# Differential attention in steps of three key tiles, and shorter seams between the stages of a decoder block

## The chip, the cores and the metric

One Trainium2 chip runs the kernel on all eight cores, each on one of the eight batch elements. The cores don't exchange anything. The time is that of the slowest core, in microseconds of the device. Engines are named as in the profile: PE is TensorE (matmuls; PEld its weight loads), ACT ScalarE, DVE VectorE, POOL GpSimd, SP the engine that only issues DMAs here.

## The reference

```python
u = rms_norm(h, attn_norm_g)
dq, dk, dv, nq, ... , ngate, mgate = split(u @ w_in)
# mixer A: differential attention, 4 heads with 2 components of 64, causal, SEQ = 4096
s = einsum('bqhcd,bkhcd->bhcqk', rope(dq), rope(dk)) * 64 ** -0.5
p = softmax(where(causal, s, -1e30))
y_a = rms_norm((p[:, :, 0] - lam * p[:, :, 1]) @ dv) * 0.2 ... @ w_branch_a
# mixer B: sparse attention, 8 heads in 2 groups: compressed keys, the top 16 blocks
# of 64 keys by compressed importance, and a window of 512
y_b = (g0 * o_c + g1 * o_s + g2 * o_w) @ w_branch_b
h = h + (sigmoid(mg0) * y_a + sigmoid(mg1) * y_b) @ w_out
h = h + swiglu(rms_norm(h, ffn_norm_g))
y = rms_norm(h, final_norm_g)
```

The model width is 1024, the FFN width 2816, 4096 tokens per core. (The factor on y_a is 1 - lambda_init, of which 0.8 stands in the kernel.)

## The kernel before

Each engine has its own instruction stream, written out by hand. Semaphores order the streams, so the order of the code within an engine is the order of its work, and a wait holds up all behind it on that engine. `build_program` runs five stages in a row on each engine: `front_diff_stage` (projections, then differential attention), `nsa_proj_stage`, `compress_stage`, `nsa_att_stage` (sparse attention with the merge of both mixers interleaved), `ffn_stage`. The scores and sums live in PSUM, eight banks of 512 f32 columns; `bk(i)` is a bank, `pr(i)` a pair.

**Projections.** x comes in 32 tiles of 128 tokens. ACT sums the squares (L532), POOL makes the factor (L309, L311), DVE norms (L592). The first eight tiles are transposed by PE (L432), the others by DMA. A *unit* is one tile times one third of the weights (8 matmuls, L467). DVE applies rope (L627 to L631), POOL adds (L332), ACT copies the values (L560). The roped q and k are transposed by PE (L446) or by DMA from SP's queue (L409). The weight thirds are issued on POOL's queue at loop positions -2 and 5; SP loads x tile 0, three constants, x tile 1, and then tiles 2 and 3 behind waits.

**Differential attention.** Queries are taken in 16 chunks of 256 rows; chunk `ch` has 2 x ch + 2 key tiles of 128. For each of four heads the chunks run in the order 15, 0, 14, 1, ... A step is two key tiles: 544 steps. Per step PE does scores for two tiles and both components (four matmuls of 64 rows and 256 columns, L492; the components use the upper and the lower half of the rows, so that pairs run at once), into one of three pairs of banks; ACT takes the exponential of 1024 columns (768 in a chunk's last step; L576) into one of eight buffers; DVE masks the diagonal tiles (L673); PE multiplies with the values, 16 matmuls of 129 columns in two steps' time (L520), into banks 4 and 5, one for each component. `diff_plan` batches two steps: scores, then the value matmuls of earlier steps. At a chunk's end DVE copies both value banks in one piece (L668) and then does the post-processing (L681 to L700), with POOL's factor (L359, L361) in between. The first scores wait until all tiles are transposed and all projections are copied out.

**Sparse attention and merge.** `nsa_steps` lays out slots: in each PE does the scores of one step (L1535, L1539, L1544) and the value matmuls of earlier steps (L1566), then `merge_plan` fills it with pieces of the merge: gates (L1584), branch products (L1598), output projection (L1615). ACT takes 744 exponentials (L1638), POOL and DVE mask (L1387, L1695), DVE reads out each finished value bank (L1655 to L1672), and a bank is only used again after that. For chunks C >= 2 DVE picks the top 16 blocks in eight units in eight slots in a row (L1711 to L1717); a DMA transposes the result; then DVE copies it eight times in one slot (L1688). After each output tile DVE adds x (L1733), squares (L1737) and, a tile later, norms (L1677). x has three buffers, and SP loads the fourth tile of a group after a store. The merge of the last group (G = 7) starts only after the branch output has been transposed by PE (L1523) and copied by DVE (L1699).

**FFN.** Gate and up (L1847), ACT silu (L1866), down (L1859). Per output tile DVE adds (L1888), squares (L1892) and norms (L1873); POOL makes the factor (L1808, L1810) and issues the store (L1812) on its queue. The program ends with a drain on each engine (L2015).

## Time and profile before

| | |
|---|---|
| median of the runs | 2863.18 us (2860.42 to 2863.27) |
| profiled execution | 2859.76 us |
| span of its slowest core (4) | 2858.2 us |
| spans of the eight cores | 2838.8 to 2858.2 us |
| mean granted TensorE clock | 0.989 to 0.992 |
| PE, ACT, DVE, POOL busy | 94%, 55%, 45%, 23% |

All rows are of the slowest core. Times count from its first instruction. A matmul's record lasts longer than the array is occupied, since matmuls are pipelined, so starts say more than durations. The stages on this core: projections until 216, differential attention 221 to 711, sparse projections and compression until 876, sparse attention until 1856, rest of the merge until 1923, FFN until 2838.

### The profile page before, as it was taken

The numbers are of one execution on the slowest core, as the hardware profiler recorded it, in microseconds if no ns is written. First come the engines' busy times: TensorE is split into PE (matmuls) and PEld (weight loads), VectorE is DVE, ScalarE is ACT, GpSimd is POOL, SyncE is SP. The second block draws the span as 40 slices with busy tenths as digits, with TensorE's granted clock in tenths as the row PEclk, the third lists the DMA queues.
The fourth block names the chain that finished last, engine by engine and source line by source line (L and its number), as shares of the span: only waits on it lengthen the run. The fifth ranks groups of instructions, "written<-read, shape, count | busy, mean of one in ns | idle before, by whom it ended". The sixth has DMA issues, their size and how long they took to land.

```text
span 2858.2 us, 60247 instructions; the slowest of 8 cores (2838.8 to 2858.2 us)
## 1 busy us (share of the span) xinstructions
PE 2689.4 (94%) x22358; PEld 1465.9 (51%) x22358; DVE 1290.0 (45%) x3365; ACT 1559.6 (55%) x1994; POOL 646.0 (23%) x998
## 2 busy tenths in 40 slices
PE   5998999999998899999999999999999999999997
PEld 3435666666555445555555555534444444444443
DVE  5783444444865576655544442352222222223222
ACT  4329999999567557778888899811011011010110
POOL 5661111111544433332323221110000000000000
PEclk9999999999999999999999999999999999999998
DMA  6987434130654563644523333368435345354341
GB/s 170 225 185 127 74 69 75 35 70 12 141 135 104 95 176 93 181 139 114 140 83 115 87 95 90 104 203 254 140 140 173 122 142 162 117 184 143 137 166 48
DMA packets 255355, 361.93 MB, mean 127 GB/s; under 512 B 186753, under 2 KB 189058, under 8 KB 250626
## 3 DMA queue, kind: packets, MB, share of 16 engines
q1 hardware_dynamic: 241714, 302.15, 36.3%
q0 software_dynamic: 13360, 55.94, 10.0%
q8 instruction: 188, 3.08, 0.5%
q14 instruction: 93, 0.76, 0.1%
HBM read 300.45 MB, written 82.31 MB: 134 GB/s over the span
## 4 chain that ended last, share of the span: by engine, by line
PE 69%; ACT 9%; issue 8%; DVE 6%; DMA 4%; SPq 2%; POOL 1%; DVEq 1%; ACTq 0%; POOLq 0%
PE pair L1847 20%; PE pair L1859 11%; ACT arena L576 8%; PE pair L1584 6%; PE pair L1544 6%; PE pair L1566 5%; PE pair L859 5%; PE pair L1598 3%; PE pair L1615 3%; PE pair L520 2%; PE pair L467 2%; PE pair L1539 2%; PE pair L492 1%; DMA arena<-arena 1%; DMA arena<-x 1%
## 5 line engine op out<-in xcount | busy, mean ns | idle before, releaser
L1638 ACT ACTIVATE arena<-pair 128x1024 bf16<-128x1024 f32 (+2 forms) x744 | 733.8, 1005 | 181.1 <-PE pair L1544 98.0
L1847 PE MATMUL pair<-arena 128*128 128x512 bf16 x2816 | 609.9, 379 | 2.2 <-DMA arena<-wgu_s 2.0
L1866 ACT ACTIVATE arena<-pair 128x512 f32<-128x512 f32 x176 | 105.1, 597 | 786.1 <-PE pair L1847 786.1
L576 ACT ACTIVATE arena<-pair 128x1024 bf16<-128x1024 f32 (+1 forms) x544 | 485.7, 1195 | 6.1 <-PE pair L492 6.0
L1847 PEld LDWEIGHTS pair<-arena 128*128 128x128 bf16 x2816 | 274.8, 98 | 335.9 <-issue 4.7
L1566 PEld LDWEIGHTS pair<-arena 128*128 128x128 bf16 x5808 | 274.2, 98 | 175.2 <-issue 51.4
L1566 PE MATMUL pair<-arena 128*128 128x65 bf16 (+1 forms) x5808 | 305.4, 196 | 32.3 <-DVE arena L1672 20.9
L1881 DVE TENSOR_TENSOR arena<-arena,pair 128x512 bf16<-128x512 f32 x176 | 121.1, 688 | 460.4 <-ACT arena L1866 460.4
L1544 PE MATMUL pair<-arena 128*128 128x512 bf16 (+3 forms) x1152 | 318.5, 363 | 2.4 <-ACT arena L1638 1.5
L1859 PE MATMUL pair<-arena 128*128 128x512 bf16 x1408 | 305.2, 379 | 0.0
L520 PE MATMUL pair<-arena 128*128 128x129 bf16 x4224 | 290.5, 221 | 4.8 <-DVE arena L668 4.0
L1584 PE MATMUL pair<-arena 128*128 128x512 bf16 x1024 | 285.9, 384 | 9.4 <-DVE arena L1699 4.9
L520 PEld LDWEIGHTS pair<-arena 128*128 128x128 bf16 x4224 | 243.5, 98 | 60.6 <-issue 60.3
L492 PE MATMUL pair<-arena 64*128 64x256 bf16 (+1 forms) x2176 | 191.7, 271 | 40.7 <-ACT arena L576 23.9
L1859 PEld LDWEIGHTS pair<-arena 128*128 128x128 bf16 x1408 | 137.7, 98 | 166.2
L1387 POOL TENSOR_TENSOR arena<-arena,tri_sb 128x128 bf16<-128x128 bf16 (+1 forms) x248 | 127.9, 516 | 410.6 <-ACT arena L1638 404.3
L467 PE MATMUL pair<-arena 128*128 128x512 bf16 x768 | 174.1, 385 | 7.1 <-DVE arena L631 6.9
L1544 PEld LDWEIGHTS pair<-arena 128*128 128x128 bf16 x1152 | 108.1, 98 | 126.5 <-issue 14.2
L1695 DVE TENSOR_TENSOR arena<-arena,tri_sb 128x256 bf16<-128x256 bf16 (+1 forms) x248 | 81.8, 332 | 164.9 <-ACT arena L1638 163.8
L1598 PE MATMUL pair<-arena 128*128 128x512 bf16 x512 | 144.9, 382 | 7.1 <-DVE arena L1723 4.6
L1808 POOL TENSOR_SCALAR arena<-arena 128x1 f32<-128x1 f32 x32 | 5.8, 182 | 631.5 <-DVE arena L1892 629.6
L1723 DVE SCALAR_TENSOR_TENSOR arena<-arena,pair 128x512 f32<-128x512 f32 x128 | 87.6, 685 | 120.7 <-PE pair L1598 119.5
(171 smaller groups left out, 2844.2 us busy)
## 6 DMA issues: line engine op xcount, KB each, us to landing
arena<-wgu_s SPq DMA_DIRECT2D x176, 512.0 KB, 4.6
arena<-wm_s SPq DMA_DIRECT2D x64, 768.0 KB, 4.6
arena<-x SPq DMA_DIRECT2D x64, 512.0 KB, 4.9
arena<-xTn_s SPq DMA_DIRECT2D x16, 1024.0 KB, 6.3
h_s<-arena SPq DMA_DIRECT2D x32, 512.0 KB, 4.3
arena<-h_s SPq DMA_DIRECT2D x32, 512.0 KB, 5.3
y<-arena POOLq DMA_DIRECT2D x32, 512.0 KB, 3.1
wgu_s<-w_gu POOLq DMA_DIRECT2D x22, 512.0 KB, 5.6
```

What stands on the lines that cost most here:

```text
L467: ins = h.matmul(bk(bank_of[n]), xg[(t // 4) % 2][:, k, (t % 4) * 128:(t % 4 + 1) * 128], W[:, i, k, :], start=k == 0, stop=k == 7, skip_g ...
L492: ins = h.matmul(B[:, 512 * s + o:512 * s + o + w], qkT[64 * s:64 * s + 64, 1, kt * 128:(kt + 1) * 128], qkT[64 * s:64 * s + 64, 0, q0:q0 ...
L520: ins = h.matmul(bk(4 + s)[:, 129 * qs:129 * qs + 129], pbuf[m % NP][:, 512 * s + o:512 * s + o + 128], dv_all[:, hd, 2 * p + kk, 0:129], ...
L576: h.activation(out=pbuf[n % NP].rearrange("p (s q) -> p s q", s=2)[:, :, 0:w], in_=src.rearrange("p (s q) -> p s q", s=2)[:, :, 0:w], func ...
L859: ins = h.matmul(bk(3 * b + bi)[:, 0:cn], xg[g % 2][:, k, (t % 4) * 128:(t % 4 + 1) * 128], Wn[:, k, c0:c0 + cn], start=k == 0, stop=k == ...
L1544: ins = h.matmul(out, KE[:, g, kt * 128:(kt + 1) * 128], Q[:, g, j, q0:q0 + w], start=True, stop=True, skip_group_check=True)
L1566: ins = h.matmul(bk(pt["bank"])[:, qs * cw:(qs + 1) * cw], PB[:, off + i * 128:off + (i + 1) * 128], V, start=first, stop=True, skip_group ...
L1584: ins = h.matmul(bk(6), wm[N % 2][:, 8 * y + k, :], xg[:, k, :], start=k == 0, stop=k == 7, skip_group_check=True)
L1598: ins = h.matmul(bk(7), wm[N % 2][:, 16 + 4 * y + k, :], (yag, ybT)[y][:, k, :], start=k == 0, stop=k == 3, skip_group_check=True)
L1638: h.activation(out=dst, in_=src, func=AF.Exp, scale=0.125)._wait_ge(qk_pe, s["e"] + 1).then_inc(ex_a, 1)
L1847: ins = h.matmul(bk(4 + 2 * (j % 2) + i), wr[J % 4][:, i, k, :], hT[G % 2][:, k, :], start=k == 0, stop=k == 7, skip_group_check=True)
L1859: ins = h.matmul(pr(t % 2)[:, 512 * n2:512 * n2 + 512], actT[:, j, qs * 128:(qs + 1) * 128], Wd[:, j, n2 * 512:(n2 + 1) * 512], start=j == ...
```

## The change

- `diff_plan` makes steps of three key tiles (the remainder of one or two tiles first): 384 steps. There are two score buffers of three banks (1536 columns, component 1 from column 768), six exponential buffers of 1536 columns, and the value banks 6 and 7. The third tile's scores wait for a count from PE's own first pair (`q0_pe`). Value matmuls are done two steps behind; a value bank is copied out and released by component.
- The chunk order begins 11, 4; the first scores wait only for the tiles of chunk 11 and for the copies of the banks that they write.
- The x loads 0 and 1 go first, 2 and 3 without waits; weight thirds 1 and 2 are issued at positions 1 and 6.
- Sparse attention: top-16 units every second slot; the eight copies in eight slots; the value matmuls that open a bank stand behind the slot's merge pieces; four x buffers; squares, norms and stores of h are moved to the next slots; the merge of group 6 ends, and that of group 7 begins, some slots earlier.
- The last output tile is done in two halves and stored from SP's queue.

```diff
 def diff_plan(order):
-    steps = [(hd, ch, p) for hd in range(4) for ch in order for p in range(ch + 1)]
...
+    for hd in range(4):
+        for ch in order:
+            t0, p = 0, 0
+            while t0 < 2 * ch + 2:
+                nt = (2 * ch + 2) % 3 if p == 0 and (2 * ch + 2) % 3 else 3
+                steps.append((hd, ch, p, t0, nt, t0 + nt == 2 * ch + 2))
+                t0 += nt
+                p += 1
+            cbatch[len(cbatch)] = len(steps) + 1
...
-    order = [x for i in range(NG) for x in (2 * NG - 1 - i, i)]
+    order = [11, 4] + [x for i in range(NG) for x in (2 * NG - 1 - i, i) if x not in (11, 4)]
...
-            if n == -2:
+            if n == 1:
                 h.dma_start(out=W[:, 1], in_=c.wdq_d[1]).then_inc(w_ld[1], 16)
-            if n == 5:
+            if n == 6:
                 h.dma_start(out=W[:, 2], in_=c.wdq_d[2]).then_inc(w_ld[2], 16)
...
     def sync(h):
-        h.dma_start(out=xt[0], in_=c.x_d[0:128, :]).then_inc(x_ld[0], 16)
+        for t in range(2):
+            h.dma_start(out=xt[t], in_=c.x_d[t * 128:(t + 1) * 128, :]).then_inc(x_ld[t], 16)
...
         for t in range(2, 4):
-            h.wait_ge(x_ld[t - 2], 16)
...
+        for b in range(ns + 2):
+            if b < ns:
+                hd, ch, p, t0, nt, last = steps[b]
+                if b >= 2:
+                    h.wait_ge(ex_a, b - 1)
+                elif b == 0:
+                    have_tiles(2 * ch + 1)
+                    h.wait_ge(rope_v, 3 * (len(ropes) - 3))
+                    h.wait_ge(dvc_a, NT - 2)
...
+                for kk in range(nt):
+                    kt = t0 + kk
+                    if kk == 2:
+                        threes += 1
+                        h.wait_ge(q0_pe, threes)
+                    q0, w = (256 * ch + 128, 128) if last and kk == nt - 1 else (256 * ch, 256)
                     for s in range(2):
+                        o = 1536 * (b % 2) + 768 * s + 256 * kk
+                        ins = h.matmul(c.ps[:, o:o + w], qkT[64 * s:64 * s + 64, 1, kt * 128:(kt + 1) * 128],
...
+                    if kk == 0 and nt == 3:
+                        ins.then_inc(q0_pe, 1)
                 ins.then_inc(qk_pe, 1)
...
+            m = b - 2
+            hd, ch, p, t0, nt, last = steps[m]
...
+            for s in range(2):
+                if p == 0 and k:
+                    h.wait_ge(ev_v, 2 * k - 1 + s)
+                if last:
+                    h.wait_ge(mask_v, 2 * k + 1 + s)
...
-                h.tensor_copy(out=ev[k % 3], in_=pr(2).rearrange("p (s q) -> p s q", s=2)[:, :, 0:258])._wait_ge(pv_pe, m + 1).then_inc(ev_v, 1)
+                for s in range(2):
+                    h.tensor_copy(out=ev[k % 3][:, s, :], in_=bk(6 + s)[:, 0:258])._wait_ge(pv_pe, 2 * m + 1 + s).then_inc(ev_v, 1)
...
-                    unit_at[at + 4 + i] = (key[0], i)
-                info[key[0]]["selT"] = at + 13
+                    unit_at[at + 4 + 2 * i] = (key[0], i)
+                info[key[0]]["selT"] = at + 21
...
+        opens = {pt["key"] for pt in pv_at[n] if pt["first"]} - {pt["key"] for pt in pv_at[n] if pt["last"]}
+        for pt in pv_at[n]:
+            pt["late"] = pt["key"] in opens
...
-            a, b = info[G]["yb1"] - 1, info[G + 1]["yb1"] + 1
+            a, b = info[G]["yb1"] - 1, info[G + 1]["yb1"] + 1 if G + 2 < NG else info["over"] - 2
...
-            a, b = info["tail"], info["tail"] + 42
+            a, b = info["over"] + 1, info["tail"] + 42
...
-    selq_at = {max(info[C]["selT"] + 6, info[C]["lastwin"] + 1): C for C in range(FULL, NG)}
+    selq_at = {max(info[C]["selT"] + 6, info[C]["lastwin"] + 1) + i: (C, i) for C in range(FULL, NG) for i in range(8)}
...
+            if t < NT - 1:
+                h.wait_ge(fin_v, t + 1)
+                h.dma_start(out=c.y_d[t * 128:(t + 1) * 128, :], in_=yo[t % 3]).then_inc(y_st[t % 3], 16)
...
+        t = NT - 1
+        for i in range(2):
+            h.wait_ge(fin_v, NT + i)
+            h.dma_start(out=c.y_d[t * 128:(t + 1) * 128, 512 * i:512 * i + 512], in_=yo[t % 3][:, 512 * i:512 * i + 512]).then_inc(last_st, 16)
+        h.wait_ge(last_st, 32)
```

## Rows read from the trace of the kernel before

**Rows 1.** The page, part 1: busy us, share of the span, instructions.
```profile
PE 2689.4 (94%) x22358; PEld 1465.9 (51%) x22358; DVE 1290.0 (45%) x3365; ACT 1559.6 (55%) x1994; POOL 646.0 (23%) x998
```
**Rows 2.** Windows: stretch, its length, then busy us (instructions) of PE, PEld, DVE, ACT, POOL; clock; DMA.
```profile
300.00:350.00 50.00, 46.00 (x664) 32.87 (x662) 25.23 (x109) 50.00 (x58) 9.14 (x19) 1.00 0.36 64
1400.00:1450.00 50.00, 47.38 (x481) 27.02 (x478) 28.45 (x71) 40.26 (x44) 16.29 (x23) 1.00 0.54 162
2000.00:2050.00 50.00, 50.00 (x234) 22.60 (x233) 17.05 (x20) 1.79 (x3) 4.83 (x11) 1.00 0.26 93
```
**Rows 3.** Timeline of ACT near 402: start, us, engine, line, operation, count.
```profile
401.83 2.02 ACT L576 ACTIVATE arena<-pair 128x768 bf16<-128x768 f32 x2
402.52 2.24 ACT L576 ACTIVATE arena<-pair 128x1024 bf16<-128x1024 f32 x2
403.43 2.25 ACT L576 ACTIVATE arena<-pair 128x1024 bf16<-128x1024 f32 x2
```
**Rows 4.** Timeline of PE, two stretches of the same stage.
```profile
226.31 0.61 PE L492 MATMUL pair<-arena 64*128 64x256 bf16 x8
226.85 1.09 PE L520 MATMUL pair<-arena 128*128 128x129 bf16 x16
227.87 0.61 PE L492 MATMUL pair<-arena 64*128 64x256 bf16 x8
228.41 1.09 PE L520 MATMUL pair<-arena 128*128 128x129 bf16 x16
229.44 0.86 PE L492 MATMUL pair<-arena 64*128 64x256 bf16 x8
...
405.82 0.39 PE L492 MATMUL pair<-arena 64*128 64x256 bf16 x4 [0.52 <-ACT arena L576]
```
**Rows 5.** Lines L492 (402 to 404 us) and L520: ns min/median/max, starts; groups, 221 to 709.
```profile
L492 PE MATMUL pair<-arena x14: 266/269/280, 401.8 to 404.0; 64*128 64x256 bf16 x14
...
L520 PE MATMUL pair<-arena x4224: 216/220/316, 223.2 to 710.7; 128*128 128x129 bf16 x192
...
L668 DVE COPY arena<-pair 128x516 f32<-128x516 f32 x63 | 43.8, 695 | 62.6 <-PE pair L520 62.6
L673 DVE TENSOR_TENSOR arena<-arena,tri_sb 128x256 bf16<-128x256 bf16 x126 | 31.0, 288 | 120.4 <-ACT arena L576 120.4
```
**Rows 6.** Timeline where the projections end and the differential attention begins.
```profile
215.85 0.58 ACT L560 CAST arena<-pair 128x512 bf16<-128x512 f32 x1 [4.59 <-PE pair L467]
216.45 1.28 ACT L569 ACT_TABLE_LOAD   x1
217.74 0.20 ACT L569 ACTIVATE arena<-arena 1x2 f32<-1x2 f32 x1
220.76 1.04 PE L492 MATMUL pair<-arena 64*128 64x256 bf16 x8 [4.95 <-DMA arena<-arena]
221.40 1.02 ACT L576 ACTIVATE arena<-pair 128x1024 bf16<-128x1024 f32 x1 [3.46 <-PE pair L492]
```
**Rows 7.** The chain in the first 60 us: start, us, what.
```profile
2.93 15.64 DMA arena<-x
...
28.72 6.65 DMA arena<-x
...
37.76 0.61 PE pair L432 x8
```
**Rows 8.** Waits of PE, 885 to 1850 us; then DVE's timeline in two places.
```profile
PE pair L1566 <- DVE arena L1672: 20.9, 21, 3.4
...
1331.88 0.23 DVE L1711 MAX8 arena<-arena 128x8 f32<-128x64 f32 x1
...
1546.22 2.63 DVE L1688 COPY arena<-angs 64x512 bf16<-64x512 bf16 x8
```
**Rows 9.** Timeline of PE where the merge of the last group begins; window 1850 to 1870.
```profile
1857.87 1.05 PE L1523 MATMUL pair<-ident_bf,arena 128*128 128x128 bf16 x16 [1.09 <-POOL arena L1410]
1863.85 3.57 PE L1584 MATMUL pair<-arena 128*128 128x512 bf16 x8 [4.92 <-DVE arena L1699]
1868.20 1.89 PE L1584 MATMUL pair<-arena 128*128 128x512 bf16 x8
...
1850.00:1870.00 20.00, 13.98 (x117) 7.09 (x115) 11.05 (x17) 4.98 (x6) 4.42 (x6) 0.83 0.46 171
```
**Rows 10.** The chain at the end; the drain; a DVE operation on half a tile.
```profile
2838.20 1.24 DVE arena L1888
...
L2015 POOLq DRAIN  x1: 8970/8970/8970, 2849.0 to 2849.0; - x1
...
L1723 DVE SCALAR_TENSOR_TENSOR arena<-arena,pair 128x512 f32<-128x512 f32 x128 | 87.6, 685 | 120.7 <-PE pair L1598 119.5
```

More of the change, by code:

```diff
@@ L263, in front_diff_stage @@
     k = -1
-    for n, (hd, ch, p) in enumerate(steps):
+    for n, (hd, ch, p, t0, nt, last) in enumerate(steps):
         if p == 0:
@@ L1173, in nsa_steps @@
         emit(lane, n)
+    info["over"] = len(slots)
     for i in range(6):
@@ L1289, in nsa_att_stage @@
     yag = cv.t(BF16, 4, 512)
-    xt = [cv.t(F32, D) for _ in range(3)]
+    xt = [cv.t(F32, D) for _ in range(4)]
     mT = cv.t(BF16, 8, 512)
@@ L1300, in nsa_att_stage @@
     g_ld = sem("mg_ld")
-    xt_ld = [sem(f"mxt_ld{i}") for i in range(3)]
+    xt_ld = [sem(f"mxt_ld{i}") for i in range(4)]
     gt_pe = sem("mgt_pe")
@@ L1311, in nsa_att_stage @@
     xs_v = sem("mxs_v")
-    h_st = [sem(f"mh_st{i}") for i in range(3)]
+    h_st = [sem(f"mh_st{i}") for i in range(4)]
     hn_st = [sem("mhn_st0"), sem("mhn_st1")]
@@ L1504, in tensor, with values @@
         started = set()
-        exw = 0
+        exw = [0]
+        def values(pt):
+            s = pt["st"]
+            br, g = s["br"], pt["g"]
+            PB = pbuf[s["e"] % NPB]
+            if exw[0] < s["e"] + 1:
+                h.wait_ge(ex_a, s["e"] + 1)
+                exw[0] = s["e"] + 1
+            if s["mp"] is not None:
+                h.wait_ge(mask_p, s["npm"])
+                h.wait_ge(mask_v, s["nvm"])
+            if pt["first"] and pt["free"] is not None:
+                h.wait_ge(rd_v, pt["free"] + 1)
+            first = pt["first"]
+            cw = 128 if br == CMP else 65
+            for (g_, kt, q0, w, off) in s["pieces"]:
+                if g_ != g:
+                    continue
+                V = vco[:, g, kt, :] if br == CMP else va[:, kt, (2 if br == WIN else 0) + g, 0:65]
+                for i in range(w // 128):
+                    qs = q0 // 128 + i
+                    ins = h.matmul(bk(pt["bank"])[:, qs * cw:(qs + 1) * cw], PB[:, off + i * 128:off + (i + 1) * 128], V,
+                                   start=first, stop=True, skip_group_check=True)
+                    first = False
+            if pt["last"]:
+                ins.then_inc(pv_pe, 1)
         for n in range(ns_all):
@@ L1546, in tensor @@
             for pt in pv_at.get(n, []):
-                s = pt["st"]
-                br, g = s["br"], pt["g"]
-                PB = pbuf[s["e"] % NPB]
-                if exw < s["e"] + 1:
-                    h.wait_ge(ex_a, s["e"] + 1)
-                    exw = s["e"] + 1
-                if s["mp"] is not None:
-                    h.wait_ge(mask_p, s["npm"])
-                    h.wait_ge(mask_v, s["nvm"])
-                if pt["first"] and pt["free"] is not None:
-                    h.wait_ge(rd_v, pt["free"] + 1)
-                first = pt["first"]
-                cw = 128 if br == CMP else 65
-                for (g_, kt, q0, w, off) in s["pieces"]:
-                    if g_ != g:
-                        continue
-                    V = vco[:, g, kt, :] if br == CMP else va[:, kt, (2 if br == WIN else 0) + g, 0:65]
-                    for i in range(w // 128):
-                        qs = q0 // 128 + i
-                        ins = h.matmul(bk(pt["bank"])[:, qs * cw:(qs + 1) * cw], PB[:, off + i * 128:off + (i + 1) * 128], V,
-                                       start=first, stop=True, skip_group_check=True)
-                        first = False
-                if pt["last"]:
-                    ins.then_inc(pv_pe, 1)
+                if not pt["late"]:
+                    values(pt)
             for kind, G, x, y, q, nq in fill.get(n, []):
@@ L1618, in tensor @@
                         ins.then_inc(wo_pe, 1)
+            for pt in pv_at.get(n, []):
+                if pt["late"]:
+                    values(pt)
     def scalar(h):
@@ L1883, in vector @@
                     fin(4 * G - 1)
-            for qs in range(4):
+            for qs in range(4 if G < NG - 1 else 3):
                 t = 4 * G + qs
```

270 lines of the change are left out of this document (131 added, 139 removed).

## The prediction

> **What bounds the kernel now.** I read the page's busy shares first [rows 1], then the windows [rows 2]. TensorE (PE) is over 90% busy nearly everywhere, so the question is where it is not the last to finish. Three regimes show. In the differential attention (221 to 711 us) ScalarE (ACT) is busy 50.0 of 50 us, so its exponentials set the pace. In the sparse attention (885 to 1850 us) PE leads with small gaps. In the FFN PE is busy 50.0 of 50. Then I read the waits of PE [rows 8] and the seams between stages in the timeline and the chain [rows 6, 7, 9, 10].
>
> The profiled execution took 2859.8 us (slowest core's span 2858.2, 1.6 outside it). The median of the runs is 2863.2, 3.4 more. I sum against the profiled one and add 3.4 at the end.
>
> **The score step, priced from the trace.** ACT starts one exponential of 2 x 384 columns at 401.83, the next at 402.52, the next at 403.43 [rows 3]: 0.69 us for 768 columns, 0.905 for 1024. The slope is 0.215 / 256 = 0.84 ns a column, the fixed part 0.05 us. So 1536 columns should take 0.905 + 2 x 0.215 = 1.33. The chunks have 2, 4, ... 32 key tiles, 272 per head. Before: 136 steps per head, 544 in all. After: the remainder step comes first, and there are 96 per head: 70 full steps of three tiles, 15 last ones of three (one half masked away), 6 of two (one of them a last one), 5 of one. ACT's sum before is 480 x 0.905 + 64 x 0.69 = 479 us; after 280 x 1.33 + 60 x 1.12 + 20 x 0.905 + 4 x 0.69 + 20 x 0.475 = 470 us. The columns stay, and only 160 x 0.05 = 8 us of fixed cost goes.
>
> The Trainium skill (Perfetto Trace Analysis, Optimizing Scalar/DVE Operations) puts the fixed cost of a ScalarE instruction reading PSUM at about 51 ns and says that larger operations help where the engine is saturated. By it the gain on ACT is also 8 us, and with ACT still the bound it leads to the time of the second rival below.
>
> Now PE. Where ACT has not yet caught up, PE repeats a batch of two steps (8 score matmuls, 16 value matmuls) every 1.56 us: 226.31, 227.87, 229.44 [rows 4]. The scores take 0.54 (four pairs 0.11 apart, then 0.2 to the first value matmul), the 16 values with the switch back 1.02, so 0.058 each and 0.10 for the switch. Against 2 x 0.905 = 1.81 for ACT, PE has 0.25 to spare. With three tiles and no new wait PE would need 0.43 + 12 x 0.058 + 0.10 = 1.22 a step against ACT's 1.33.
>
> But there is a new wait. A step's halves lie 768 columns apart in three banks, so the third tile of half 0 shares the middle bank with the first tile of half 1. PE waits on q0_pe, counted up by its own first pair, before the third pair. The Trainium skill (TensorEngine Tiling (Array Packing), Gotcha 1) says that row tiles must not access one PSUM bank at once and that software must see to it. That is this wait. Nothing in the trace before has PE waiting on its own matmul. The nearest rows: a score matmul lasts 0.27 to 0.28, and PE's wait for an exponential ends 0.14 after it (two exponentials from 403.43 end at 405.68, the score matmul starts at 405.82) [rows 3 to 5]. So the third pair starts 0.42 after the first instead of 0.23: 0.20 more. Bounds: nothing (if the counter were seen at once), and 0.30 more. I take 0.20. Queued behind the wait are the third pair, all value matmuls of the step before last, and through them ACT.
>
> PE per full step: third pair at 0.42, first value at 0.62, 12 values and switch 0.79: 1.415 us, above ACT's 1.33. **PE becomes the bound.** Last steps: 0.57 + 10 values 0.68 = 1.25. Two tiles: 0.32 + 0.56 = 0.88 (last one 0.71). One tile: 0.20 + 0.33 = 0.53. Sum: 280 x 1.415 + 60 x 1.25 + 20 x 0.88 + 4 x 0.71 + 20 x 0.53 = 502 us.
>
> Three buffers become two. Scores of step b now wait for the exponential of b-2. A 1024-column exponential lasts 1.33 from start to end, beyond its 0.905 slot (the one started at 403.43 ends at 402.52 + 2.24 = 404.76 [rows 3]); a 1536-column one should last 1.33 + 2 x 0.215 = 1.75. Loop: scores done 0.70 after their start, exponential to 2.49, next scores 2.63, for two steps: 1.32 each. That is under 1.415 and costs nothing, except after a one-tile step, where PE comes back 0.25 early: 20 x 0.25 = 5 us. The value bank's copy to SBUF (L668, 0.695 us [rows 5]) is split, so half of it, some 0.4, must fit behind the next scores (0.62). It does; the masks (0.29 each) likewise. For DVE being late now and then I add 3 us. Start: the first exponential to the third step's scores is 1.75 + 0.14 = 1.9, and the sum lacks two scores, 1.25. From first exponential to last value matmul: 1.9 + 502 - 1.25 + 5 + 3 = 510.6 us. Before it was 221.4 to 711.0 [rows 5, 6], 489.6. **So +21 us**, bounds -15 (wait free, ACT the bound: its sum of 470 and half of the 10 us that 489.6 lies above 479 now) and +55 (0.10 more on 340 steps).
>
> **Seam into this stage.** PE idles 4.95 us for the last transposes, and the first exponential starts at 221.40 [rows 6]. The new order begins with chunk 11, whose tiles are long there. Then the last value cast (215.85), the table load (216.45, 1.28 us) and the small exponential (217.74) are last: the first exponential at 217.95. **-3.4 us.** If the projections' last DVE copies come late, -2.
>
> **Start.** The chain has the second x tile landing 15.6 us after its issue and another 6.65 us wait for x; PE streams from 37.8 [rows 7]. Now x tiles 0 and 1 go first and two waits on SP's queue are gone. The second weight third is issued later on POOL's queue, past the sums of three tiles. Tile 6 (issued at 28.72, landed at 35.38) is issued when tile 2 is normed; tiles 1 and 2 land some 6 to 9 us earlier, so about 6 for the chain. The weight third, 2 MB, is needed eight units later and may be late by 1 to 4. I take **-5**, bounds -9 and +2.
>
> **Sparse attention.** The number of exponentials is unchanged, and the plan gains one empty slot (+1.1). PE waits 20.9 us in 21 pieces for a value bank that DVE has not read out [rows 8]. The pieces stand where DVE does eight top-16 units in eight slots (about 1.4 us each, L1711 to L1717) or eight copies in a row (2.63 us at 1546.2, behind a square and a norm) [rows 8]. The change spreads both and puts opening value matmuls behind the slot's merge matmuls. I take two thirds, **-13 net**, bounds -20 and 0. Other waits (the masks behind POOL's wait for transposes, the merge weights' DMA, 9 us) stay. The fourth x buffer takes a wait for a store out of SP's queue; nothing on PE hangs on it.
>
> **Seam at the last merge.** PE idles 1.1 and 4.9 us around the transposes at 1857.9, then runs eight matmuls in 3.57 us instead of 1.8 [rows 9], the granted clock being 0.83 over these 20 us. The last group's first gates and branch products (10 pairs, 4.3 us) now start before. Also the copy behind the transposes no longer queues behind two norms. **-6.5**, bounds -8 and -3.
>
> **End.** After the last matmul (2838.2): add, square, norm on whole tiles (1.24 each), a store on POOL's queue, whose landing POOL awaits; then its DRAIN takes 8.97 us from 2849.0 [rows 10]. After: halves (half the columns, 0.69 each by L1723 [rows 10]), POOL's sums done about 3 us after the last matmul, at 2841.3; the last store is SP's, so DRAIN starts then and ends at 2850.3; SP's store lands at about 2845 beside it. **-7.5**, bounds -8.5 and -5.
>
> Sum: 2859.8 - 5 - 3.4 + 21 - 13 - 6.5 - 7.5 = 2845.4, and with the 3.4 to the median: **2848.8 us**.
>
> **Rivals.** (1) *The round trip is dearer.* If the third pair starts 0.52 after the first, 0.10 later than I take, the stage grows by 34 us more: 2883. It decides from 0.06 more per step (340 x 0.06 = 20 us), above 2868.9. For it: nothing shows the wait itself. Against: both its parts are read, within 0.02. 0.13. (2) *ACT stays the bound.* If the wait is hidden, the stage is 36 us shorter than forecast: 2813. For it: PE has 0.11 us of slack a step without the wait, and the wait may cost less than its two parts. Against: the slack is half the price. 0.12. (3) *The gaps in the sparse attention do not close*, because the waits move to another readout or PE takes the next stall: up to 13 us more, 2858 to 2862. 0.20. Forecast: 0.55, own range 2836 to 2859.
>
> The range 2820 to 2866 leaves out most of the two outer rivals, 0.18 in all. Within 0.2% (5.7 us, about what runs of this kernel tell apart) is 2857.5 to 2868.9. Faster: 0.50 + 0.12 + 0.10 = 0.72. Same: 0.05 + 0.10 + 0.02 = 0.17. Slower: 0.11.
>
> **What would show it.** Full steps 1.41 us apart with ACT idle in each (0.08), the group of exponentials waiting for the score matmuls; third pairs 0.42 behind first ones; the stage about 510 us. ACT at 50.0 of 50 us would prove rival 2, steps of 1.5 us rival 1. First exponential near 213 (218 less the start's 5). PE's wait for the readout under 8 us. No gap over 2 us at the last merge; DRAIN starting 3 us after the last matmul. Wrong above all if the 0.20 is wrong: each 0.01 is 3.4 us.

## The result, and the profile after

The changed kernel takes 0.997 of the time before, 95% interval [0.9961, 0.9979]: 8.6 us less by the ratio, about 2854 us where before's median over the same 20 runs is 2862.65. The forecast was 2848.8 and faster by 14.4. (The changed kernel's plain median, 2884.28 us of 20 runs, is no guide: in half of its executions one die held a lower granted clock, and the ratio leaves such executions out for both kernels.) The profiled execution took 2849.47 us against 2859.76; its slowest core is again number 4, with a span of 2847.9 us, and the eight spans go from 2827.9 to 2847.9.

The page of the changed kernel, part 1, answers to [rows 1]; parts of the chain and of the costliest groups follow:

```profile
PE 2734.0 (96%) x22358; PEld 1473.7 (52%) x22358; DVE 1301.8 (46%) x3433; ACT 1568.1 (55%) x1834; POOL 631.3 (22%) x998
...
PE 84%; DMA 4%; issue 3%; DVE 3%; SPq 2%; ACT 2%; POOL 1%; DVEq 0%; POOLq 0%; ACTq 0%
PE ps L1878 20%; PE ps L1890 11%; PE ps L526 10%; PE ps L495 7%; PE ps L1604 7%; PE ps L1586 7%; PE ps L1542 5%; PE ps L867 5%; PE ps L1617 3%; PE ps L461 3%; PE ps L1634 2%; PE ps L1581 2%; DMA arena<-wm_s 1%; ACT arena L1660 1%; POOL arena L327 1%
```

ACT has 160 instructions fewer, as the steps went from 544 to 384. The scores (now L495) and values (L526) of the differential attention hold 17% of the chain, and its exponentials, now L582, are not among the first fifteen lines. That fits a bound that has moved there from ACT to PE, and the windows say the same beside [rows 2] (stretch, its length, busy us and instructions of PE, PEld, DVE, ACT, POOL; clock; DMA):

```profile
300.00:350.00 50.00, 48.47 (x622) 31.74 (x620) 23.88 (x106) 47.58 (x38) 8.57 (x18) 1.00 0.34 61
1400.00:1450.00 50.00, 48.46 (x500) 27.78 (x496) 30.21 (x72) 41.31 (x44) 16.68 (x28) 1.00 0.71 206
2000.00:2050.00 50.00, 50.00 (x234) 22.66 (x232) 17.38 (x20) 2.39 (x4) 5.45 (x12) 1.00 0.33 114
```

ACT was at 50.00 in the first stretch and is at 47.58. PE gained 1.08 in the second.

The time by stage, of core 4 of the profiled executions (from starts and ends of the stages' first and last matmuls and exponentials), and as the median over all eight cores, which takes most of the scatter between cores out. The compression counts with the sparse attention here:

| us | core 4: before, after, difference | eight cores: before, after, difference | forecast |
|---|---|---|---|
| end of the projections | 215.8, 212.8, -3.0 | 217.3, 210.9, -6.4 | -5 |
| from there to the first exponential | 5.6, 2.0, -3.6 | 5.4, 2.0, -3.4 | -3.4 |
| differential attention, first exponential to last value matmul | 489.6, 523.6, +34.0 | 488.0, 520.4, +32.4 | +21 |
| sparse projections, to their last matmul | 144.3, 144.4 | 144.3, 144.3 | 0 |
| compression and sparse attention, to the last exponential | 999.4, 974.1, -25.3 | 987.6, 969.0, -18.6 | -13 |
| last merge, to the first FFN matmul | 68.7, 62.0, -6.7 | 69.2, 62.3, -6.9 | -6.5 |
| FFN, to its last matmul | 914.8, 917.0, +2.2 | 915.0, 914.9 | 0 |
| last matmul to the end | 20.0, 12.0, -8.0 | 20.0, 12.0, -8.0 | -7.5 |

Two terms are off, in opposite directions (by the medians): the differential attention lost 11 us more than forecast, and the sparse attention gained 6 more.

**The step.** PE's timeline of the changed kernel, at the same moment as [rows 3] (start, us, engine, line, operation, count):

```profile
400.46 0.72 PE L495 MATMUL ps<-arena 64*128 64x256 bf16 x6
401.11 0.86 PE L526 MATMUL ps<-arena 128*128 128x129 bf16 x12
401.91 0.72 PE L495 MATMUL ps<-arena 64*128 64x256 bf16 x6
402.56 0.86 PE L526 MATMUL ps<-arena 128*128 128x129 bf16 x12
```

A step takes 401.91 - 400.46 = 1.45 us (forecast 1.415; the median of the full steps is 1.448). Six scores span 0.72, and one lasts 0.28, so the third pair starts 0.44 after the first. The new wait lies ahead of it. The first value matmul comes 0.65 after the first score, and the next score 0.80 after that. For ACT, the costliest form of its group (count, busy, mean ns, idle before it and who ended it), between 300 and 700 us:

```profile
L582 ACT ACTIVATE arena<-ps 128x1536 bf16<-128x1536 f32 x217 | 304.3, 1453 | 16.7 <-PE ps L495 16.1
```

ACT idled 16.7 us ahead of 217 full exponentials, 0.08 us each on average, where [rows 2] show an engine that never rests. The two value banks are now copied one at a time (L675, 422 ns each), where both together took 695 ns [rows 5].

**The start** (the chain: start, us, what). The second x tile's 15.64 us is gone from the chain. In its place stand a constant that DVE's angles need (`invf`) and, on this core, the second weight third, which PE found 2.1 us late:

```profile
2.92 15.56 DMA arena<-invf
...
32.69 14.72 DMA arena<-w_dqkv
```

**The seam into the differential attention**, beside [rows 6]:

```profile
212.72 1.39 PE L495 MATMUL ps<-arena 64*128 64x256 bf16 x12
212.83 0.59 ACT L566 CAST arena<-ps 128x512 bf16<-128x512 f32 x1 [4.59 <-PE ps L461]
213.43 1.28 ACT L575 ACT_TABLE_LOAD   x1
214.73 0.20 ACT L575 ACTIVATE arena<-arena 1x2 f32<-1x2 f32 x1
214.84 4.08 ACT L582 ACTIVATE arena<-ps 128x1536 bf16<-128x1536 f32 x3
```

Scores now run during the last cast. Cast, table load and small exponential end the wait for the first big one, as priced.

**Sparse attention.** PE's waits, 905 to 1856 us (us in total, times, the longest), beside [rows 8]:

```profile
PE ps L1604 <- DMA arena<-wm_s: 6.1, 3, 2.7
PE ps L1542 <- DVE arena L1694: 5.9, 12, 1.2
PE ps L1581 <- ACT arena L1660: 4.4, 12, 0.8
PE ps L1634 <- DVE arena L1755: 3.7, 4, 1.6
```

The wait for a value bank's readout (L1542 on L1694) fell from 20.9 to 5.9 us. It was forecast at "under 8".

**The last merge.** PE's timeline at the last transposes (L1565), beside [rows 9]:

```profile
1862.13 1.06 PE L1565 MATMUL ps<-ident_bf,arena 128*128 128x128 bf16 x16
1864.42 1.02 PE L1617 MATMUL ps<-arena 128*128 128x512 bf16 x4 [1.24 <-DVE arena L1713]
1865.28 1.89 PE L1604 MATMUL ps<-arena 128*128 128x512 bf16 x8
```

And the window there (columns as in [rows 2]):

```profile
1860.00:1880.00 20.00, 18.77 (x98) 8.29 (x96) 8.26 (x13) 3.84 (x7) 0.72 (x1) 1.00 0.44 154
```

Of gaps of 1.1 and 4.9 us, one of 1.24 is left. Eight gate matmuls take 1.89 us where the first eight took 3.57, and the granted clock of the window is 1.00 where it was 0.83.

**The end**, beside [rows 10]: first the chain, then the drains (count, ns min/median/max, first and last start).

```profile
2829.88 6.06 PE ps L1890 x28
2835.96 0.70 DVE arena L1935
```

```profile
L2064 POOLq DRAIN  x1: 9317/9317/9317, 2838.4 to 2838.4; - x1
...
L2064 SPq DRAIN  x1: 7/7/7, 2842.4 to 2842.4; - x1
```

POOL's DRAIN starts 2.5 us after the last matmul (2835.9) instead of 10.8, and lasts 9.32. SP, which now has the last store, is through at 2842.4, well inside it.

### The profile page after: what moved, and what is told of

The parts are those of the page before. It is cut to its first block, busy times and chain, and to the rows that moved or that the text cites. A ratio compares the mean times of both kernels' runs of the same rounds, so it can differ in the third digit from the quotient of the medians.

```text
span 2847.9 us, 60267 instructions; the slowest of 8 cores (2827.9 to 2847.9 us)
## 1 busy us (share of the span) xinstructions
PE 2734.0 (96%) x22358; PEld 1473.7 (52%) x22358; DVE 1301.8 (46%) x3433; ACT 1568.1 (55%) x1834; POOL 631.3 (22%) x998
## 3 DMA queue, kind: packets, MB, share of 16 engines
q0 software_dynamic: 13216, 55.42, 10.2%
## 4 chain that ended last, share of the span: by engine, by line
PE 84%; DMA 4%; issue 3%; DVE 3%; SPq 2%; ACT 2%; POOL 1%; DVEq 0%; POOLq 0%; ACTq 0%
PE ps L1878 20%; PE ps L1890 11%; PE ps L526 10%; PE ps L495 7%; PE ps L1604 7%; PE ps L1586 7%; PE ps L1542 5%; PE ps L867 5%; PE ps L1617 3%; PE ps L461 3%; PE ps L1634 2%; PE ps L1581 2%; DMA arena<-wm_s 1%; ACT arena L1660 1%; POOL arena L327 1%
## 5 line engine op out<-in xcount | busy, mean ns | idle before, releaser
L1660 ACT ACTIVATE arena<-ps 128x1024 bf16<-128x1024 f32 (+2 forms) x744 | 733.1, 1005 | 158.1 <-PE ps L1586 84.4
L1878 PE MATMUL ps<-arena 128*128 128x512 bf16 x2816 | 610.1, 379 | 4.2 <-DMA arena<-wgu_s 3.8
L1899 ACT ACTIVATE arena<-ps 128x512 f32<-128x512 f32 x176 | 105.1, 597 | 789.3 <-PE ps L1878 789.3
L582 ACT ACTIVATE arena<-ps 128x1536 bf16<-128x1536 f32 (+4 forms) x384 | 494.0, 1345 | 28.3 <-PE ps L495 27.4
L1878 PEld LDWEIGHTS ps<-arena 128*128 128x128 bf16 x2816 | 274.8, 98 | 338.1 <-issue 7.2
L1542 PEld LDWEIGHTS ps<-arena 128*128 128x128 bf16 x5808 | 277.6, 98 | 161.0 <-issue 22.2
L1914 DVE TENSOR_TENSOR arena<-arena,ps 128x512 bf16<-128x512 f32 x176 | 121.1, 688 | 462.0 <-ACT arena L1899 462.0
L1586 PE MATMUL ps<-arena 128*128 128x512 bf16 (+3 forms) x1152 | 316.4, 361 | 3.6 <-ACT arena L1660 2.2
L1542 PE MATMUL ps<-arena 128*128 128x65 bf16 (+1 forms) x5808 | 307.9, 195 | 12.3 <-DVE arena L1694 5.9
L526 PE MATMUL ps<-arena 128*128 128x129 bf16 x4224 | 310.6, 221 | 2.3 <-DVE arena L681 1.2
L1890 PE MATMUL ps<-arena 128*128 128x512 bf16 x1408 | 305.2, 379 | 0.0
L1604 PE MATMUL ps<-arena 128*128 128x512 bf16 x1024 | 281.4, 379 | 6.5 <-DMA arena<-wm_s 6.4
L526 PEld LDWEIGHTS ps<-arena 128*128 128x128 bf16 x4224 | 243.4, 98 | 48.5 <-issue 10.1
L495 PE MATMUL ps<-arena 64*128 64x256 bf16 (+1 forms) x2176 | 243.4, 272 | 17.7 <-issue 2.1
L1890 PEld LDWEIGHTS ps<-arena 128*128 128x128 bf16 x1408 | 137.6, 98 | 166.3
L461 PE MATMUL ps<-arena 128*128 128x512 bf16 x768 | 172.4, 382 | 10.8 <-DVE arena L637 8.3
L495 PEld LDWEIGHTS ps<-arena 64*128 64x128 bf16 x2176 | 86.8, 94 | 145.4 <-issue 105.2
L1586 PEld LDWEIGHTS ps<-arena 128*128 128x128 bf16 x1152 | 103.3, 97 | 112.2 <-issue 13.0
L1709 DVE TENSOR_TENSOR arena<-arena,tri_sb 128x256 bf16<-128x256 bf16 (+1 forms) x248 | 85.1, 346 | 158.9 <-ACT arena L1660 157.7
L1617 PE MATMUL ps<-arena 128*128 128x512 bf16 x512 | 143.9, 379 | 2.6 <-DMA arena<-arena 1.3
```

What stands on the lines that cost most here:

```text
L461: ins = h.matmul(bk(bank_of[n]), xg[(t // 4) % 2][:, k, (t % 4) * 128:(t % 4 + 1) * 128], W[:, i, k, :], start=k == 0, stop=k == 7, skip_g ...
L495: ins = h.matmul(c.ps[:, o:o + w], qkT[64 * s:64 * s + 64, 1, kt * 128:(kt + 1) * 128], qkT[64 * s:64 * s + 64, 0, q0:q0 + w], start=True, ...
L526: ins = h.matmul(bk(6 + s)[:, 129 * qs:129 * qs + 129], pbuf[m % NP][:, o:o + 128], dv_all[:, hd, t0 + kk, 0:129], start=(p == 0 and kk == ...
L582: h.activation(out=pbuf[n % NP].rearrange("p (s q) -> p s q", s=2)[:, :, 0:w], in_=src.rearrange("p (s q) -> p s q", s=2)[:, :, 0:w], func ...
L1542: ins = h.matmul(bk(pt["bank"])[:, qs * cw:(qs + 1) * cw], PB[:, off + i * 128:off + (i + 1) * 128], V, start=first, stop=True, skip_group ...
L1586: ins = h.matmul(out, KE[:, g, kt * 128:(kt + 1) * 128], Q[:, g, j, q0:q0 + w], start=True, stop=True, skip_group_check=True)
```

## The experiments

Ten kernels, each the changed kernel with one part altered. Stage times are medians over the eight cores of one profiled execution. The changed kernel's are 520.4 (differential attention), 969.0 (sparse attention, with the compression), 62.3 (last merge) and 12.0 (end). How far such a median scatters can be read from the sparse attention: the changed kernel and the six of experiments 1 to 4, 7 and 8 have it alike, and theirs go from 967.1 to 972.4 us.

### 1. The bank that two tiles share

```diff
-                    if kk == 2:
+                    if kk == 2 and b < 2:
                         threes += 1
                         h.wait_ge(q0_pe, threes)
...
-                        o = 1536 * (b % 2) + 768 * s + 256 * kk
+                        o = 1536 * (b % 2) + 768 * s + 256 * (1 if kk == 2 and s == 0 and b >= 2 else kk)
```

> Leaves out: from the third step on, component 0's scores of the third tile are written over those of the second (bank 0), so no two row halves share a bank and the wait on q0_pe is gone; the output is wrong for that, all sizes and counts of matmuls and exponentials stay. Theory (the round trip of PE's own count is the price): a full step is 1.447 us with the third pair 0.437 after the first; without the wait the third pair starts at 0.23, PE needs 1.24, ACT's 1.33 to 1.35 is the bound again, and the stage from first exponential to last value matmul falls from 523.6 to about 478 us: ratio to the kernel before 0.981, some 2807 us. Rival (the loop through two score buffers and the long exponential is the bound, and the wait is hidden in it): the step stays above 1.41, the stage above 510, ratio 0.993 to 0.997.

Ratio to before 0.9843 [0.9819, 0.9867]; the stage took 484.7 us. PE's timeline of this run:

```profile
400.44 0.50 PE L495 MATMUL ps<-arena 64*128 64x256 bf16 x6
400.88 0.86 PE L526 MATMUL ps<-arena 128*128 128x129 bf16 x12
401.79 0.50 PE L495 MATMUL ps<-arena 64*128 64x256 bf16 x6
```

Its window (columns as in [rows 2]):

```profile
300.00:350.00 50.00, 48.22 (x669) 34.45 (x668) 23.20 (x101) 49.61 (x40) 8.26 (x17) 1.00 0.37 64
```

The six scores shrink from 0.72 to 0.50 us, so the wait is 0.22 of each three-tile step. The period falls to 1.35 only, because ACT (49.61 of 50) is then the bound; its full exponentials start 1.33 apart in the median. The stage is 35.7 us shorter, where 45.6 was expected (from 523.6 to 478). The theory holds and the rival (a stage above 510) falls. The Trainium skill (TensorEngine Tiling (Array Packing), Gotcha 1) says that software has to keep different row tiles from accessing one PSUM bank at the same time; these 35.7 us are the price of doing so by a semaphore in this loop. What happens where row tiles do meet in a bank, no run here shows.

With the wait gone, the stage is 3.3 us shorter than the 488.0 of the kernel before, where the count of instructions promised 8. In experiment 3, which has two-tile steps within the rest of the change, the stage takes 491.7, and against that one it is 7.0 us shorter. The Trainium skill (Perfetto Trace Analysis, Optimizing Scalar/DVE Operations) says that larger operations can help where the engine is saturated; here ACT is, and these 7.0 us agree.

### 2. The same wait twice in a step

```diff
-                    if kk == 2:
+                    if kk and nt == 3:
...
-                    if kk == 0 and nt == 3:
+                    if kk < 2 and nt == 3:
                         ins.then_inc(q0_pe, 1)
```

> A second wait of the same kind: the second pair waits for the first, the third for the second. Theory: each costs 0.437 where an unwaited pair costs 0.115, all of it on PE's path: third pair at 0.87, full step 1.447 + 0.437 = 1.88, over 340 steps 148 us: about 3000 us. Rival (part of the wait hides behind the exponential's loop): the step grows by half of it or less, under 1.67, time under 2930.

The profiled execution took 3003.4 us, the stage 673.5, so 153.1 more for 340 steps, 0.45 each (expected: 148, and about 3000). PE's timeline in one step:

```profile
402.49 0.28 PE L495 MATMUL ps<-arena 64*128 64x256 bf16 x2
402.93 0.28 PE L495 MATMUL ps<-arena 64*128 64x256 bf16 x2 [0.15 <-PE ps L495]
403.37 0.28 PE L495 MATMUL ps<-arena 64*128 64x256 bf16 x2
403.58 0.75 PE L526 MATMUL ps<-arena 128*128 128x129 bf16 x10
```

Pairs start at 402.49, 402.93 and 403.37. The round trip of a semaphore from PE to itself, from start to start, is 0.44 us: 0.28 for the matmul and 0.15 after it. The forecast had put it together from 0.28 and 0.14. None of the second wait hides behind the exponentials, so the rival (under 2930 us) falls.

### 3. Steps of two tiles with everything else kept

Of the changed kernel this takes out the steps of three tiles and their two buffers, and keeps the rest (chunk order, loads, early scores, sparse attention, end):

```diff
-    pbuf = [cf.t(BF16, 1536) for _ in range(NP)]
+    pbuf = [cf.t(BF16, 1024) for _ in range(NP)]
...
+                B = pr((0, 1, 3)[x % 3])
...
+                for kk in range(2):
```

> The changed kernel with the score steps of the kernel before (two tiles, three pair buffers, batches of two steps, value banks 4 and 5 copied whole), but with the new loads, the new chunk order and the early first scores, new sparse attention and new end. Theory: the steps of three tiles alone cost 34 us (523.6 against 489.6 us for the stage), and all that gained lies elsewhere: stage 490, time 2852 - 34 = 2818, ratio to the kernel before 0.985. Rival (the gains elsewhere come in part from the new steps' timing, or the stage is longer in the new frame): 2835 or more, ratio above 0.990.

Median 2822.76 us, ratio 0.986 [0.9836, 0.9884]. The stage took 491.7 us (490 expected, and 488.0 in the kernel before), and the others are those of the changed kernel within 1.2 us. So start, seams, sparse attention and end are together worth some 40 us, and the three-tile steps take some 30 of them back (28.7 by the stage, 31 by the ratios). This version beats both kernels. PE repeats two steps every 1.83 us, close to ACT's 2 x 0.905:

```profile
400.45 0.88 PE L504 MATMUL ps<-arena 64*128 64x256 bf16 x8
401.26 1.09 PE L532 MATMUL ps<-arena 128*128 128x129 bf16 x16
402.28 0.88 PE L504 MATMUL ps<-arena 64*128 64x256 bf16 x8
```

In its window ACT is at 50.00 again:

```profile
300.00:350.00 50.00, 45.92 (x657) 32.55 (x657) 25.66 (x110) 50.00 (x58) 9.17 (x19) 1.00 0.36 64
```

### 4. Hiding the wait behind value matmuls

The third pair moves between the value matmuls of the two components:

```diff
+                third = nt == 3 and b >= 2
+                scores(range(2) if third else range(nt))
...
             for s in range(2):
+                if s == 1 and third:
+                    scores(range(2, 3))
```

> The third pair of scores is moved between the value matmuls of the two components, so that six value matmuls run while PE's own count comes back. Nothing is left out. Theory (a switch between the two tilings costs PE about as much as the wait): a full step becomes 0.115 + 0.218 + 5 x 0.058 + 0.150 + 0.218 + 5 x 0.058 + 0.150 = 1.43 us against 1.447: at most 5 us less over 340 steps, stage (median of the cores, 520.4 now) 515 to 521. Rival (the wait is dead time that anything can fill): the step falls to about 1.33, ACT's pace, the stage to 485.

Ratio 0.9976 [0.9951, 1.0]. The stage took 526.7 us, 6.3 longer, where 515 to 521 was expected, and the rival's 485 is far off. PE's timeline:

```profile
401.42 0.52 PE L535 MATMUL ps<-arena 128*128 128x129 bf16 x6
401.87 0.28 PE L485 MATMUL ps<-arena 64*128 64x256 bf16 x2
402.09 0.52 PE L535 MATMUL ps<-arena 128*128 128x129 bf16 x6
402.54 0.39 PE L485 MATMUL ps<-arena 64*128 64x256 bf16 x4
402.86 0.52 PE L535 MATMUL ps<-arena 128*128 128x129 bf16 x6
```

The wait is hidden, as nothing stands idle ahead of 401.87. But PE now changes between the value matmuls (128 rows) and the scores (64 rows) four times a step instead of twice. Six values take 401.42 to 401.87, 0.45, where at 0.058 each they need 0.35; the pair takes 0.22 to the next value matmul, where pairs stand 0.115 apart. The two further changes cost 0.2 us together, what the wait did, and the period (401.42 to 402.86) is 1.44 again.

So the loss of 6.3 us lies outside the full steps. PE waits more for exponentials and masks than in the changed kernel, which has 0.6 and 1.2 us of these two, as one would expect where the scores of a step are complete later (waits of PE in this stage: us in total, times, the longest):

```profile
PE ps L485 <- ACT arena L591: 4.9, 18, 0.6
PE ps L535 <- DVE arena L690: 2.7, 5, 0.8
```

### 5. The sparse attention as before

Units, copies, order of the value matmuls, x buffers, places of squares and norms, and the last group's merge as in the kernel before:

```diff
-                    unit_at[at + 4 + 2 * i] = (key[0], i)
-                info[key[0]]["selT"] = at + 21
+                    unit_at[at + 4 + i] = (key[0], i)
+                info[key[0]]["selT"] = at + 13
...
-            pt["late"] = pt["key"] in opens
...
-    selq_at = {max(info[C]["selT"] + 6, info[C]["lastwin"] + 1) + i: (C, i) for C in range(FULL, NG) for i in range(8)}
+    selq_at = {max(info[C]["selT"] + 6, info[C]["lastwin"] + 1): C for C in range(FULL, NG)}
...
-            a, b = info["over"] + 1, info["tail"] + 42
+            a, b = info["tail"], info["tail"] + 42
```

> The changed kernel with the sparse attention and merge of the kernel before (its three functions; only the four counters of the last transposes stay one). Theory: the gain of 25 us there and of 7 us at the last merge is the change's own: time 2852 + 32 = 2884, ratio to the kernel before 1.008; PE's wait for the readout of a value bank back at 20 us in some 20 pieces. Rival (the traces differ by DMA luck, my forecast of 13 and 6.5 was the true size): 2872, ratio 1.004.

Ratio 1.0072 [1.0051, 1.0093]. Sparse attention 996.7 (+27.7), last merge 69.4 (+7.1), and the wait for the readout is back (waits of PE, 905 to 1856 us, columns as above):

```profile
PE ps L1573 <- DVE arena L1678: 24.6, 21, 3.9
PE ps L1573 <- DVE arena L1701: 5.1, 9, 1.7
```

With the rest of the change but without this part, the kernel is 0.7% slower than before.

### 6. Its three parts, one at a time

First, eight units in eight slots again, with the transpose of the result as early as before:

```diff
-                    unit_at[at + 4 + 2 * i] = (key[0], i)
-                info[key[0]]["selT"] = at + 21
+                    unit_at[at + 4 + i] = (key[0], i)
+                info[key[0]]["selT"] = at + 13
```

> Only the spreading of the top-16 units is undone: eight in eight slots again, the transpose at +13. Theory (the gain in the sparse attention comes from DVE being free to read out value banks): the six waits at the units of chunks 4 to 7 (8.3 us before) come back: stage from the projections' end to the last exponential +8 us (969.0 now, median of the cores), PE's wait for the readout from 5.9 to about 14 us. Rival (the gain comes from the shifted merge and the fourth x buffer): no more than 2 us.

Then eight copies in one slot again; as in the kernel before, they also stand ahead of the slot's readouts:

```diff
-            if n in selq_at:
-                C, i = selq_at[n]
...
+                C = selq_at[n]
+                for i in range(8):
```

> Only the eight copies of the transposed selection are put back into one slot. Theory: the waits at 1272, 1402, 1546 and 1702 us of the kernel before (8.5 us) come back in part, since squares and norms no longer stand in the same slots: +5 to +8 us in this stage, again as PE's wait for the readout. Rival: no more than 2 us.

Then the opening value matmuls ahead of the slot's merge matmuls again:

```diff
-            pt["late"] = pt["key"] in opens
+            pt["late"] = False
```

> Only the order within a slot is undone: value matmuls that open a bank stand before the slot's merge pieces again. Theory: a piece of the merge (two to three matmuls, 0.4 to 0.6 us) no longer covers the readout, so each of the 12 waits left grows and others appear: +3 to +6 us. Rival (the order is without effect, since the waits left are DVE's own): within 1 us.

The waits of PE between 885 and 1850 us in total, those of them for the readout, and the stage, all as medians over the eight cores (the first two rows for comparison):

| kernel | all waits | for the readout | sparse attention |
|---|---|---|---|
| before | 44.7 | 20.7 | 987.6 |
| changed | 27.9 | 5.2 | 969.0 |
| experiment 5: all three undone, with x buffers, squares and norms, last merge | 48.9 | 20.7 | 996.7 |
| dense units | 37.2 | 10.2 | 983.9 |
| copies in one slot | 37.8 | 8.7 | 982.9 |
| opening matmuls early | 34.6 | 12.5 | 978.5 |

Each part alone lengthens the stage, by 14.9, 13.9 and 9.5 us where 8, 5 to 8 and 3 to 6 were expected, and each brings back waits for the readout. These are stage times of one profiled execution each. Alike stages scatter from 967.1 to 972.4, so the first two can't be ranked, and the third stands 6 us above the highest. The ratios carry them in part: copies in one slot 0.9986 [0.9974, 0.9998], worse than the changed kernel's 0.997; opening matmuls early 0.9958 [0.9939, 0.9978], in which the 9.5 us don't show; the dense units have none. These kernels and the changed one ran on different chips. By the lowest time of each, they stand 19, 13 and 7 us above the changed kernel's 2847.2. The three losses add up to 38.3, all together cost 27.7. A stall that two of them can cause would count once; that was not tested.

The wait on the readout is not the whole of it. With the copies in one slot it grows by 3.5 us, but all waits by 9.9, among them the output projection's on DVE's addition (waits of PE in this run, 905 to 1856 us):

```profile
PE ps L1542 <- DVE arena L1694: 8.2, 8, 3.5
PE ps L1634 <- DVE arena L1755: 6.4, 4, 3.8
```

The stage moves by 1.3 to 1.6 us for each us of waits in these four kernels. A part of the rest goes with the granted clock: core 4 had 1.00 in the changed kernel and 0.98 in experiment 5 (windows, the changed kernel's first; the clock follows POOL):

```profile
885.00:1850.00 965.00, 929.67 (x9576) 541.13 (x9577) 528.11 (x1530) 783.87 (x865) 296.72 (x511) 1.00 0.43 120
```

```profile
885.00:1850.00 965.00, 897.05 (x9060) 524.96 (x9229) 506.27 (x1502) 755.33 (x836) 303.03 (x500) 0.98 0.43 114
```

An estimate of its size: the mean granted clock of the stage is 0.992 in the changed kernel and 0.986 in experiment 5 (medians of the eight cores). What is missing to the full clock makes 8.1 us of 969.0 and 14.3 of 996.7, so 6 us more. With the 21.0 us of further waits that is 27, and 27.7 was measured. In the three kernels with one part undone the same count gives 0, 2 and 0 us, and 2 to 5 us are left, no more than the scatter. What lowered the clock was not settled.

### 7. The loads at the start as before

```diff
-            if n == 1:
+            if n == -2:
                 h.dma_start(out=W[:, 1], in_=c.wdq_d[1]).then_inc(w_ld[1], 16)
-            if n == 6:
+            if n == 5:
...
-        for t in range(2):
-            h.dma_start(out=xt[t], in_=c.x_d[t * 128:(t + 1) * 128, :]).then_inc(x_ld[t], 16)
+        h.dma_start(out=xt[0], in_=c.x_d[0:128, :]).then_inc(x_ld[0], 16)
...
+        h.dma_start(out=xt[1], in_=c.x_d[128:256, :]).then_inc(x_ld[1], 16)
         for t in range(2, 4):
+            h.wait_ge(x_ld[t - 2], 16)
```

> The changed kernel with the loads at the start as they were before: the second x tile behind other small loads, the two waits back on SP's queue, the second weight third issued early. Theory (the transfers' order ended the start): the last projection matmul comes later by what it gained, 6.4 us by the median of the cores (217 instead of 211), and the rest of the kernel follows it one for one, the first exponential at 219 instead of 213: about 6 us, a ratio to the kernel before near 0.999 instead of 0.997. Rival (the later exponential of the other early edits, the chunk order or the chip's own scatter between runs moved it): under 2 us.

Ratio 0.9994 [0.9971, 1.0018]. The projections end at 219.9 instead of 210.9, and the first exponential comes at 221.9: 9.0 us, more than the 6.4 expected. The edit undoes the order of the loads, the waits and the weights' places at once, so which of them gave how much stays open. The chain of its slowest core has x where the changed kernel had the constant:

```profile
3.07 16.69 DMA arena<-x
...
29.92 9.82 DMA arena<-x
```

### 8. The end as before

```diff
-            h.wait_ge(sq_v, t + 1 + (t == NT - 1))
+            h.wait_ge(sq_v, t + 1)
...
-            if t < NT - 1:
-                h.wait_ge(fin_v, t + 1)
-                h.dma_start(out=c.y_d[t * 128:(t + 1) * 128, :], in_=yo[t % 3]).then_inc(y_st[t % 3], 16)
+            h.wait_ge(fin_v, t + 1)
+            h.dma_start(out=c.y_d[t * 128:(t + 1) * 128, :], in_=yo[t % 3]).then_inc(y_st[t % 3], 16)
```

> The changed kernel with the FFN stage's end as it was before: last tile as a whole, its sum and its store on POOL's queue. Theory (POOL's DRAIN starts only when its own queue has seen the last store land): the time from the last matmul to the end goes from 12.0 back to 20.0 us, the DRAIN itself stays at 9.0 to 9.3 us, and starts 11 us after the last matmul instead of 2.5; about 8 us, a ratio near 1.000 instead of 0.997. Rival (what helped was the halved tile, and DRAIN's length depends on what is outstanding): 2 to 4 us, with a DRAIN of another length.

Ratio 0.9993 [0.9982, 1.0005]. From the last matmul to the end it is 20.0 us on all cores again (19.9 to 20.0). On its slowest core the last matmul ends where DVE's addition takes over in the chain:

```profile
2846.02 1.24 DVE arena L1909
```

The drain of the same core:

```profile
L2037 POOLq DRAIN  x1: 8970/8970/8970, 2856.8 to 2856.8; - x1
```

It lasts 8.97 us, and starts 10.8 after the last matmul instead of 2.5. Its length hardly changes (9.32 in the changed kernel, 0.35 more, against the gain), while its start moves by 8.3: the theory holds, and the rival's 2 to 4 us fall. The edit undoes the halves and the move of the store together, so how the 8 us divide between them was not tested.

## Why the prediction was right in sum and where it was wrong

**The stage of three tiles: right in mechanism, short in size.** "PE becomes the bound" held: experiment 1 takes the wait out and ACT is the bound again. The term that was mis-sized is the time to the first value matmul, put at 0.62 and measured at 0.655 in the full steps, and at 0.602 for 0.57 in the last ones (medians of the trace). Half of that is the round trip (0.42, came at 0.437), half the change from scores to values behind it (0.20, came at 0.218). The 12 values with the change back were right (0.79, came at 0.793). Over 340 steps this makes 12 us, where the stage (520.4) exceeds the forecast 510.6 by 9.8.

In the other direction went the loop through two score buffers, put at 5 us. PE waited for an exponential only 0.6 us in the whole stage (core 4), and the 1536-column one lasts 1.45 us from start to end, not 1.75: the forecast had scaled it from a 1024-column one of 1.33, where the shortest in that trace last 1.02. The 3 us allowed for DVE were 1.2. What makes up the remaining 4 us was not taken apart. The other 1.6 us of the miss come from the kernel before, whose stage took 488.0 us by the median and 489.6 on core 4, from which the forecast started.

**The rivals.** The dearer round trip (third pair at 0.52) did not come: 0.44. ACT as the bound did not come either: experiment 1 shows it needs the wait gone. It also shows that the lower bound of -15 for this stage was out of reach: without any wait it came to 484.7 us and not to 475. The gaps of the sparse attention closed for the most part; experiment 5 brings them back, with 27.7 us.

**The sparse attention: right cause, too small.** The term was two thirds of the 20.9 us wait for the readout, less 1.1. By the medians that wait fell by 15.5, three quarters, and the failed step is that the others "stay": all waits together fell by 16.8, the masks' (L1695, now L1709) from 4.4 to 1.7 among them. The stage gained 18.6. On core 4 it gained 25.3 with 13.6 us fewer waits (48.9 to 35.3). The granted clock of the stage rose from 0.988 to 0.995 on this core, by the same estimate worth 7 us; the remaining 5 stay open.

**Start, seams, end.** The start gave 6.4 us by the median and 3.0 on core 4 (forecast 5), where the weight third was late by 2.1, inside the 1 to 4 allowed for; experiment 7 brings 9.0 us back. What the forecast did not have is the constant that now lands last. The seam gave 3.4 to 3.6 (3.4), the last merge 6.7 to 6.9 (6.5), the end 8.0 (7.5). DRAIN starting 3 us after the last matmul was close (2.5), and experiment 8 bears the cause out.

**The sum.** The forecast for the profiled execution was 2845.4 and it took 2849.5. By the medians the misses are +11.4 for the stage of three tiles, -5.6 for the sparse attention, and -1.4, 0, -0.4 and -0.5 for start, seam, last merge and end: two thirds of the first are cancelled by the others. That the total came so close is in part luck, and says less than the table of stages.

## What to carry to other kernels

When wider operations save an engine's fixed cost, price what the new layout makes the other engine do: here 8 us saved on ACT by the count were bought with a 0.22 us wait in 340 steps on PE, which had 0.11 to spare in each. A change that bundles a doubtful part with sound ones should be taken apart: without the three-tile steps the same work gives 40 us instead of 9. Where PE leads by a little, spread bursts of the engine that frees its banks, and count the waits of all kinds, as they moved together here.

## What the runs showed of the hardware

- A PE wait on PE's own matmul is 0.44 us from start to start of the two: 0.28 of the matmul and 0.15 behind it. Experiment 2, with a second wait in each of 340 steps, lengthens the stage by 0.45 per wait.
- Changing between 64-row scores and 128-row values cost about 0.1 us each way in this loop: score to value 0.22 where pairs stand 0.115 apart, value to score 0.15 where values stand 0.058 apart. Two more of them in a step took back what experiment 4 had won by hiding the wait.
- POOL's DRAIN at the end took 8.97 us on all 16 cores of the two kernels with the old end, where it starts 10.8 to 11.0 us after the last matmul, and 9.32 on all 80 cores of the ten with the new one, where it starts 2.4 to 2.5 us after. In the changed kernel SP, with the last store, was through 5.3 us before it ended (2842.4, 2847.7).
- A constant of 16 KB, the fifth load issued on SP's queue in the first 3 us, took 15.6 us to land (13.9 to 17.4 on the eight cores), as long as the x tile of 512 KB that was on the chain before. With x ahead, the chain went to this constant and, on core 4, to the second weight third. What the loads share was not taken apart.
